# Third attention unit ahead of the second keys and HGRN gating; state decay, decay exponentials, head norm and first loads reordered

**Trace summary.** One profiled execution on the slowest core, in us unless ns is written; L12 is line 12 of the kernel. 1 busy time (PEld: TensorE's weight loads), 2 busy tenths in 40 slices (PEclk: granted clock), 3 DMA queues, 4 the chain that ended last, 5 costly groups with the idle time before them and its releaser, 6 DMA issues.

```text
span 2694.2 us, 68313 instructions; the slowest of 8 cores (2683.3 to 2694.2 us)
## 1 busy us (share of the span) xinstructions
PE 2432.9 (90%) x20832; PEld 1435.1 (53%) x20832; DVE 1815.9 (67%) x4664; ACT 1331.1 (49%) x2279; POOL 1327.6 (49%) x1498
## 2 busy tenths in 40 slices
PE   3489999999999999999998999999999999999996
PEld 2255555555555555555555555555555555555553
DVE  1177676676677667667667767767767777776774
ACT  1145455455455455445455555545545545544542
POOL 2154555554555555454545455445455545545543
PEclk8699999999999999999999999999999999999998
DMA  9932644635554532332574232232233234133122
GB/s 162 143 64 57 111 87 79 113 80 93 105 96 82 113 82 46 79 77 47 127 229 132 63 82 63 62 82 63 61 79 75 50 82 82 46 78 83 50 67 60
DMA packets 360835, 231.01 MB, mean 86 GB/s; under 512 B 298400, under 2 KB 333728, under 8 KB 358688
## 3 DMA queue, kind: packets, MB, share of 16 engines
q1 hardware_dynamic: 325152, 192.05, 30.3%
q0 software_dynamic: 35328, 34.61, 9.7%
HBM read 157.38 MB, written 50.86 MB: 77 GB/s over the span
## 4 chain that ended last, share of the span: by engine, by line
PE 32%; DVE 23%; issue 22%; POOL 13%; ACT 6%; DVEq 1%; DMA 1%; ACTq 1%; POOLq 1%; SPq 0%
PE P L369 20%; PE P L360 9%; DVE lf L744 6%; POOL S L997 5%; DVE O_bf L802 4%; POOL rq L969 3%; POOL qqT L975 3%; DVE S L789 3%; DVE O_bf L847 2%; DVE tR L830 2%; DVE Mm L737 1%; ACT EK L587 1%; DVE tR L831 1%; POOL rq L967 1%; ACT L577 1%
## 5 line engine op out<-in xcount | busy, mean ns | idle before, releaser
L369 PE MATMUL P<-Win,xT 128*128 128x512 bf16 (+1 forms) x4608 | 1094.3, 391 | 31.6 <-DMA Win<-w_in 29.0
L369 PEld LDWEIGHTS P<-Win,xT 128*128 128x128 bf16 x4608 | 448.1, 103 | 519.9 <-issue 152.9
L360 PE MATMUL P<-xT,Win 128*128 128x128 bf16 x8192 | 496.0, 221 | 10.8 <-DMA Win<-w_in 9.2
L360 PEld LDWEIGHTS P<-xT,Win 128*128 128x128 bf16 x8192 | 477.8, 99 | 41.0 <-issue 12.3
L448 PE MATMUL P<-Wout,OT 128*128 128x512 bf16 x2048 | 485.6, 380 | 3.2 <-DVE tY L854 2.0
L986 POOL TENSOR_TENSOR qa<-tR 128x256 bf16<-128x256 f32 x128 | 94.0, 734 | 542.9 <-DVE tR L828 542.9
L448 PEld LDWEIGHTS P<-Wout,OT 128*128 128x128 bf16 x2048 | 191.8, 98 | 218.0 <-issue 7.8
L847 DVE SCALAR_TENSOR_TENSOR O_bf<-pms,rden,gate_a 128x64 bf16<-128x64 f32 x1024 | 220.1, 276 | 65.5 <-DVE rden L841 65.3
L649 ACT ACTIVATE tT<-P 128x512 f32<-128x512 f32 x128 | 76.4, 597 | 379.8 <-PE P L369 379.8
L997 POOL TENSOR_TENSOR S<-S,ab 128x512 f32<-128x512 f32 x120 | 124.5, 1037 | 274.9 <-ACT ab L597 274.9
L1004 POOL TENSOR_TENSOR xr<-xr,tY 128x1024 f32<-128x1024 f32 x64 | 150.3, 2348 | 202.0 <-DVE tY L854 202.0
(11 more groups left out here) (95 smaller groups left out, 4040.3 us busy)
## 6 DMA issues: line engine op xcount, KB each, us to landing
xt<-x SPq DMA_DIRECT2D x64, 512.0 KB, 4.1
xr<-x SPq DMA_DIRECT2D x64, 512.0 KB, 3.8
x<-xr SPq DMA_DIRECT2D x32, 512.0 KB, 3.4
out<-xr SPq DMA_DIRECT2D x32, 512.0 KB, 3.0
Win<-w_in POOLq DMA_DIRECT2D x12, 1024.0 KB, 21.2
w_in<-w_in POOLq DMA_DIRECT2D x12, 1024.0 KB, 12.7
Win<-w_in SPq DMA_DIRECT2D x12, 1024.0 KB, 10.9
Wout<-w_out POOLq DMA_DIRECT2D x2, 2048.0 KB, 18.7
```

Source lines behind the costliest of these rows:

```text
L360: ins = pe.matmul(bank[:, hh * 128:(hh + 1) * 128], lhsT=Wg[j][:, c, hh * 128:(hh + 1) * 128], rhs=xT[:, c, :], start=(c == 0), stop=(c == 7))
L369: ins = pe.matmul(bank[:, 0:w], lhsT=xT[:, c, :], rhs=Wg[j][:, c, :], start=(c == 0), stop=(c == 7))
```

**Timings so far.**

| | before |
|---|---|
| median of three runs | 2802.95 us (2696.11 to 2827.99) |
| the profiled execution's own time | 2695.71 us |
| its span on the slowest core | 2694.2 us |
| spans of the eight cores | 2683.3 to 2694.2 us |
| TensorE busy over the span | 2432.9 us, 90% |
| VectorE / ScalarE / GpSimd busy | 1815.9 (67%) / 1331.1 (49%) / 1327.6 (49%) us |
| TensorE busy from 142 to 1420 us | 1198.10 of 1278.00 us, granted clock 0.97 |
| TensorE busy from 60 to 100 us | 18.05 of 40.00 us, granted clock 0.74 |
| TensorE, the first 128x512 projection behind the fourth unit's values, two steps in a row | 1520.14 and 1560.90 us |

**Computes.**

```python
# for each of 2 layers, x: (16, 2048, 1024) float32
h = rms_norm(x, g_pre)
q_h, f_h, i_h, z_h, q_a, k_a, v_a, z_a = split(h @ w_in)        # 1024 -> 6400
# HGRN2: 8 heads of 128; f = lb + (1-lb)*sigmoid(f_h), k = 1-f, q = silu(q_h)
#   S_t = diag(f_t) S_{t-1} + k_t i_t^T,   o_t = S_t^T q_t       (computed in chunks)
o_h = rms_norm(o, g_head) * silu(z_h)                            # norm per head
# sliding window (128) attention, 16 query heads of 64, 2 kv heads, rotary, a sink per head
o_a = attention(rotary(q_a), rotary(k_a), v_a, sinks) * silu(z_a)
y = concat(o_h, o_a) @ w_out                                     # 2048 -> 1024
x = x + rms_norm(y, g_post)
```

**Patch.**

- VectorE: `out_att(c, 2)` moves ahead of `keys(n, 1)` and `out_hgrn(c, 1)`.
- ScalarE: `decay(c)` moves ahead of `exp_cur(c, 1)`; `exp_prev(c, 2)` moves ahead of the second `exp_bk` and `exp_bq`; `state_bf(c, 1)` moves behind `square_y` and `copy_v(n, 0)`.
- GpSimd: `head_norm(c, 1)` moves ahead of `queries(n, 0)`; the first layer's last weight loads are spread anew around the first tile's work, and `Wout` is loaded behind the first tile's gates.
- Start: two of the nine constants get a semaphore of their own, so the first square, norm and transposes do not wait for the others; `gpost` and the first residual tile are loaded within the first step.

```diff
         load_x(0)
-        for t_, c_ in ((ident, c_ident), (tribf, c_tribf), (mprev, c_mprev), (mcur, c_mcur), (m0, c_m0),
-                       (gpre, g_pre_t), (lbt, lb_t)):
+        for t_, c_ in ((ident, c_ident), (gpre, g_pre_t)):
+            sp.dma_start(out=t_[:], in_=c_).then_inc(s_const0, 16)
+        for t_, c_ in ((m0, c_m0), (lbt, lb_t), (tribf, c_tribf), (mprev, c_mprev), (mcur, c_mcur)):
             sp.dma_start(out=t_[:], in_=c_).then_inc(s_const, 16)
...
         sp.dma_start(out=esink[:].rearrange("p l v -> p (l v)"), in_=sinks.rearrange("(o l) v -> o (l v)", o=1).partition_broadcast(128)).then_inc(s_const, 16)
-        sp.dma_start(out=gpost[:], in_=g_post[0:1, :].partition_broadcast(128)).then_inc(s_gpost, 16)
         load_cs(0)
         load_cs(1)
-        load_xr(0)
         load_x(1)
...
                 load_wout(1)
+            if n == 0:
+                sp.dma_start(out=gpost[:], in_=g_post[0:1, :].partition_broadcast(128)).then_inc(s_gpost, 16)
+                load_xr(0)
             if c is not None:
...
 
-        pe.wait_ge(s_const, 16 * n_const)
+        pe.wait_ge(s_const0, 16 * n_const0)
         X(0)
...
                 proj_T(n, F_ + 1, P1, s_F)
+            if c == 0:
+                pe.wait_ge(s_const, 16 * n_const)
             if c is not None:
...
 
+        square_x(0)
         act.wait_ge(s_const, 16 * n_const)
...
         act.activation(out=C1[:], in_=C1[:], func=AF.Exp).then_inc(s_lbe, 1)
-        square_x(0)
         for n, c, d in steps():
...
             if c is not None:
+                if not last(c):
+                    decay(c)
                 exp_cur(c, 1)
+                exp_prev(c, 2)
             if n is not None:
...
             if c is not None:
-                if not last(c):
-                    decay(c)
-                exp_prev(c, 2)
                 square_o(c, 1)
...
                 exp_prev(c, 3)
-                if not last(c):
-                    state_bf(c, 1)
                 exp_cur(c, 3)
...
                 copy_v(n, 0)
+            if c is not None and not last(c):
+                state_bf(c, 1)
+            if n is not None:
                 copy_v(n, 1)
...
 
+        norm_x(0)
+        dve.wait_ge(s_const0, 16 * n_const0)
+        copy_xT(0)
         dve.wait_ge(s_const, 16 * n_const)
...
         dve.wait_ge(s_lb, 4)
-        norm_x(0)
-        copy_xT(0)
         for n, c, d in steps():
...
                     norm_x(n + 1)
+            if c is not None:
+                out_att(c, 2)
             if n is not None:
...
                 out_hgrn(c, 1)
-                out_att(c, 2)
             if n is not None and n + 1 < G:
...
         rstd(0, ssx, rx, D, s_sqx, s_rxa, s_rx, s_xn)
-        for j in (QA_ + 1, KV_, Q_, Q_ + 1):
+        for j in (QA_ + 1, KV_, Q_):
             load_group(j)
-        pool.wait_ge(s_const, 16 * n_const)
         FIRST_RECAST = 4
...
             if n == 0:
+                load_group(Q_ + 1)
+            if n is not None:
+                rotate(n, 1, qav[:, :, 1], 8)
+            if n == 0:
                 load_group(V_)
-            if n is not None:
-                rotate(n, 1, qav[:, :, 1], 8)
             if c is not None:
                 head_norm(c, 0)
+            if n is not None:
+                rotate(n, 2, kav, 2)
             if n == 0:
                 load_group(V_ + 1)
-            if n is not None:
-                rotate(n, 2, kav, 2)
-            if n == 0:
                 load_group(Z_)
...
                 rstd(n + 1, ssx, rx, D, s_sqx, s_rxa, s_rx, s_xn)
+            if c is not None:
+                head_norm(c, 1)
+            if n is not None:
+                queries(n, 0)
+                queries(n, 1)
             if n == 0:
-                load_group(Z_ + 1)
-                load_group(ZA_)
-                load_group(ZA_ + 1)
-                load_wout(0)
-                load_wout(1)
-            if n is not None:
-                queries(n, 0)
-            if c is not None:
-                head_norm(c, 1)
-            if n is not None:
-                queries(n, 1)
+                for j in (Z_ + 1, ZA_, ZA_ + 1):
+                    load_group(j)
             if d is not None:
...
                 residual(d)
+            if n == 0:
+                pool.wait_ge(s_const, 16 * n_const)
             if n is not None:
...
                 gate(n, 1)
+            if n == 0:
+                load_wout(0)
+                load_wout(1)
             if n is not None and 0 <= n - FIRST_RECAST < N_RECAST:
```

More of the change, by code:

```diff
@@ L162, in build_program @@
         pcb, pmsb = pc.bitcast(BF16), pms.bitcast(BF16)
+        s_const0 = sem("const0")
         s_const = sem("const")
@@ L244, in build_program @@
         s_yx = sem("yx")
-        n_const = 9
+        n_const0, n_const = 2, 7
         N_RECAST = len(GROUPS) + 4
@@ L1030, in _ @@
                     if n == 0:
-                        load_group(V_)
+                        load_group(Q_ + 1)
                     if n is not None:
                         rotate(n, 1, qav[:, :, 1], 8)
+                    if n == 0:
+                        load_group(V_)
                     if c is not None:
                         head_norm(c, 0)
-                    if n == 0:
-                        load_group(V_ + 1)
                     if n is not None:
@@ L1040, in _ @@
                     if n == 0:
+                        load_group(V_ + 1)
                         load_group(Z_)
```

**Outcome.** Run time went down by 8.3%.

The changed kernel is faster: the ratio of its time to that of the kernel before is 0.9167, with a 95% interval of 0.9112 to 0.9222.

What follows compares the result with a forecast made beforehand. TensorE was taken to bound the steady stretch; 2696 us less 130 for steady waits, less 8 at the start, plus 8 for new short waits gave 2566 us, between 2530 and 2640.

Steps and rivals of the forecast that it cites:

- The limit and the wait: Steady stretch: TensorE limits, 94% busy, waiting 109.3 us, about 2 us in nearly every step, for the third attention unit's gating.
- the steady waits: TensorE's waits over the loop: 124.0 us gone in 2400, or about 130 us over the whole loop.
- The earlier state decay: On VectorE: decay no longer held up for its factors brings the next tile's norm forward by 1 to 1.5 us.
- The clock: Steady stretches: busier TensorE granted 0.91, not 0.97, adds some 150 us, kernel about 2715 us; chance of slower 0.04.
- taking the third unit out of the line: On VectorE: third unit's gating, behind the next tile's norm, ends near 1517, before TensorE asks at about 1517.7.
- The later keys and HGRN gating: On VectorE: second keys and HGRN gating fall 1 us later at most, with slack.
- The start: GpSimd's queries and gates no longer stand behind 18.19 us of issuing weight loads; 8 us counted, as loads still limit.
- New short waits: Some new short waits were expected to cost 8 us against the gain.

**Why the prediction was wrong.**

The time forecast was 2566 us within 2530 to 2640, and the kernel took 2468. The direction, the bound and the wait were right; the gain was 228 us where 130 had been counted.

- **The limit and the wait: right.** TensorE was said to wait about 2 us per step for the gating of the third attention unit, 109.3 us in all. After the change 10.6 us of it are left, and TensorE's idle time over the span fell from 261.3 to 123.1 us. Those 138.2 us stand against 130 us counted: 130 for the steady waits and 8 for the start, less 8 for new waits. The earlier state decay was to bring the next tile's norm forward by 1 to 1.5 us; counted from the first value projections it came 1.14 us earlier.
- **The clock: the step that failed.** The sum, 2696 - 130 - 8 + 8 = 2566 us, treated the wait as costing its own length, and had the clock only as a danger, a busier TensorE being granted 0.91 in place of 0.97. It went the other way, from 0.97 to 1.00. The trace of before had it: in the stretch of 4.3 us behind the wait the granted clock was 0.60 (between its two levels, 1.2 and 2.4 GHz, mostly the lower one), and 32 projections that take 6.91 us at full clock took 8.59 us. This happened behind 45 of 59 such waits, and behind none after the change. Over the run all projections of this kind (4608 matmuls) cost 1094.3 us before and 1018.6 after: 76 us that stood in no term of the sum. Eight matmuls of no use in the idle time, with all other engines' orders untouched, brought them to 1016.0 us and the kernel from 2695 to between 2627 and 2647 us; a wait of 2.3 us put into the changed kernel brought them to 1109.4 us and the kernel to 2711 us. So the idle time is shown to cause the fall. A wait of 2.0 us cost 3.7 where the slow stretch followed, and 3.3 on average; why 14 of the 59 waits, no shorter than the others, had none behind them stays open.
- The Trainium skill's "TensorE: Matmul & The Clock Gate", Part 1, says that the array's clock follows how busy it has lately been, half rate after idling and full rate after work. The traces agree with its direction: 0.60 behind the wait read, 1.00 where there is none; behind 14 of the 59 waits the projections nevertheless ran at full rate. The same part has a limiter to 13/16 of full clock once three cores of a die run dense matmuls. The profiled execution of the changed kernel, with eight cores 95% busy, shows 1.00 throughout its steady stretches, so this execution does not show that limit, nor the way in which the forecast saw the gain lost.
- **Which move does it: only half seen.** The forecast gave the wait's end to taking the third unit out of the line. With that move alone the kernel took 2515 us; with every move but that one, 2474 us, as fast as the whole. Both remove the same wait, so their gains do not add up: 180 and 221 us alone (the 221 with the start's 12 to 17 us in them), about 225 together. The forecast had noted that row norm and HGRN gating waited 1.46 and 1.11 us for GpSimd, which is 2.57 us in a line that was 2.02 us late; that sum would have told that removing these waits might be enough. With VectorE's order put back, the third unit's gating ends 2.92 us earlier than in the kernel before, counted from the first value projections. Of this 0.93 us is the row norm itself, 0.75 in place of 1.68 us, which the forecast had not counted.
- **The later keys and HGRN gating: half right, without effect.** Both were to fall up to 1 us later. Counted from the start of the first value projections, the second keys came 0.33 us later (at 1.87 in place of 1.54 us), and the HGRN gating came earlier, at 2.47 in place of 3.32 us, since its head norm no longer kept it waiting.
- **The start: mis-sized.** 8 us were counted; the start's moves alone gave 12 to 17 us. TensorE's first wait, for the first tile's norm, fell from 27.7 to 10.4 us with them; its waits for weights rose from 38.2 to 53.8 us, so most of that is not gained. GpSimd's 18 us of issuing the loads of `Wout` are not gone either: in the changed kernel 17.84 us of it stand in the chain of waits at 101.84 us, now in front of the second tile's rotated queries.
- **New short waits: right.** 8 us were set aside; waits for the exponential of the current block rose by 9.4 us, from 2.4 to 11.8 us.

The main cause of the outcome is one: TensorE no longer idles for 2 us in front of the fourth unit's values, which gives back the idle time and the clock that the idle time took, 138 and 76 of 228 us, the start's part among the former. The remaining 14 us are busy time of other matmuls, in part the tails that the profile counts as busy in front of a wait; they were not traced further.

**What to carry to other kernels.**

Price an idle gap of TensorE together with the matmuls behind it: ask for the granted clock in windows of a few microseconds after the gap, and compare the same matmuls there and elsewhere, since an average of 0.97 can hide 0.60 where it matters. Count then how many of the gaps have the slow stretch: here it was 45 of 59, and taking the step read for all of them promised 29 us too much of the filled gap. When a late line is a chain of several waits, add them up: if the waits alone are longer than the lateness, removing them may be as good as reordering the engine that ends the line (here it was, 2474 us, with the start's 12 to 17 us in it, against 2515), and doing both gains nothing twice. A cheap test of whether lost time is the clock's is to fill the gap with useless matmuls.

**What the runs showed of the hardware that was not expected.**

A gap of 2.0 to 2.4 us once in a step, with TensorE otherwise busy, had a slow stretch behind it in 45 of 59 steps. With the gap filled to 0.3 to 0.7 us no step had one, and the longest waits of the changed kernel between 200 and 2400 us, six of 1.2 to 1.5 us, left the granted clock at 1.00 as well.

The same row norm on VectorE (128x1024, float32 to bf16) has a median of 1680 ns before and 746 ns after (columns: shortest/median/longest, first and last start). Before:

```profile
L714 DVE TENSOR_SCALAR xk<-xt,rx x64: 745/1680/1684, 26.8 to 2595.4; 128x1024 bf16<-128x1024 f32 x64
```

After:

```profile
L720 DVE TENSOR_SCALAR xk<-xt,rx x64: 744/746/1359, 9.7 to 2369.1; 128x1024 bf16<-128x1024 f32 x64
```

Before, it ran beside GpSimd's 128x512 product for the queries; after, beside GpSimd's head norm on 4 columns. In return one of the state decay's products on GpSimd lasts 2.03 us where it runs beside VectorE's scan, and 1.04 us before, beside other work. The "GPSIMD Engine Reference" of the Trainium skill, in its section "Specifications", says that GpSimd shares its way into on-chip memory with VectorE and meets contention there in some kinds of instruction; the traces agree with it as far as such pairs go, but no run here isolated one.
